# More sample keys and the masks loaded during the projection, prompt blocks merged in pairs on GpSimd, padded queries filled by three engines

**Trace summary.** One profiled execution on the slowest core, in us unless ns is written; L12 is line 12 of the kernel. 1 busy time (PEld: TensorE's weight loads), 2 busy tenths in 40 slices (PEclk: granted clock), 3 DMA queues, 4 the chain that ended last, 5 costly groups with the idle time before them and its releaser, 6 DMA issues.

```text
span 1350.2 us, 26544 instructions; the slowest of 8 cores (1338.7 to 1350.2 us)
## 1 busy us (share of the span) xinstructions
PE 1146.5 (85%) x7999; PEld 621.4 (46%) x7999; DVE 797.4 (59%) x1674; ACT 574.9 (43%) x1188; POOL 436.1 (32%) x623
## 2 busy tenths in 40 slices
PE   2498979999984566299999977999999999899990
PEld 1255746655552332144544443555555555444440
DVE  0175747878873585123555564766666666177776
ACT  0165534546664222213354543655555555222222
POOL 2243553343433333044312110232231210175551
PEclk9798989999997677599999988999999999999995
DMA  9833391200002899899614242456464340423221
GB/s 133 124 55 67 103 176 48 69 26 17 15 25 51 137 182 154 128 174 146 134 63 106 68 122 47 48 69 88 63 79 48 32 48 1 136 83 121 94 102 54
DMA packets 143498, 116.02 MB, mean 86 GB/s; under 512 B 62678, under 2 KB 127618, under 8 KB 143298
## 3 DMA queue, kind: packets, MB, share of 16 engines
q0 software_dynamic: 104880, 56.02, 33.8%
q1 hardware_dynamic: 38482, 58.32, 13.7%
HBM read 140.04 MB, written 30.27 MB: 126 GB/s over the span
## 4 chain that ended last, share of the span: by engine, by line
PE 49%; DVE 4%; issue 2%; DMA 2%; ACT 1%; DVEq 0%; POOL 0%; ACTq 0%; POOLq 0%
PE psum L1614 23%; PE psum L1631 11%; PE psum L1517 7%; PE psum L1546 4%; PE psum L1529 2%; DMA arena<-wg 2%; PE psum L1534 1%; DVE arena L1802 1%; DVE arena L1864 0%; PE psum L1578 0%; DVE arena L1775 0%; ACT arena L1756 0%; DVE arena L1877 0%; PE psum L1556 0%; DVE arena L1785 0%
## 5 line engine op out<-in xcount | busy, mean ns | idle before, releaser
L1614 PE MATMUL psum<-arena 128*128 128x424 bf16 (+1 forms) x1760 | 316.9, 343 | 1.3 <-DVE arena L1830 0.7
L1614 PEld LDWEIGHTS psum<-arena 128*128 128x128 bf16 x1760 | 172.6, 98 | 145.4 <-issue 5.0
L624 PE MATMUL psum<-arena 128*128 128x512 bf16 (+3 forms) x952 | 201.4, 363 | 15.9 <-DMA arena<-wN 9.3
L1631 PE MATMUL psum<-arena 128*128 128x512 bf16 (+1 forms) x748 | 163.5, 381 | 3.8 <-DVE arena L1830 2.7
L793 ACT ACTIVATE arena<-psum,arena 128x256 bf16<-128x256 f32 (+1 forms) x320 | 115.9, 445 | 109.6 <-DVE arena L710 61.1
L577 POOL TENSOR_TENSOR arena<-arena 128x512 bf16<-128x512 f32 (+3 forms) x85 | 93.7, 1104 | 186.6 <-DVE arena L734 146.0
L624 PEld LDWEIGHTS psum<-arena 128*128 128x128 bf16 (+1 forms) x952 | 102.9, 118 | 88.0 <-issue 29.5
L1517 PE MATMUL psum<-arena 128*128 128x512 bf16 (+1 forms) x640 | 124.6, 349 | 20.8 <-PEq L922 19.2
L1843 DVE SCALAR_TENSOR_TENSOR arena<-arena 128x424 f32<-128x424 f32 (+1 forms) x110 | 70.9, 644 | 95.5 <-ACT arena L1739 84.1
L1768 DVE TENSOR_TENSOR arena<-psum,arena 128x512 f32<-128x512 f32 (+1 forms) x80 | 44.2, 592 | 125.3 <-PE psum L1529 112.5
L1631 PEld LDWEIGHTS psum<-arena 128*128 128x128 bf16 (+1 forms) x748 | 73.8, 99 | 92.8 <-issue 6.8
(11 more groups left out here) (203 smaller groups left out, 1720.9 us busy)
## 6 DMA issues: line engine op xcount, KB each, us to landing
arena<-cb POOLq DMA_DIRECT2D x64, 256.0 KB, 14.1
arena<-wup POOLq DMA_DIRECT2D x44, 256.0 KB, 5.3
arena<-xp SPq DMA_DIRECT2D x16, 512.0 KB, 3.8
z_scr<-arena SPq DMA_DIRECT2D x16, 512.0 KB, 2.7
arena<-z_scr SPq DMA_DIRECT2D x16, 512.0 KB, 3.7
y_p<-arena SPq DMA_DIRECT2D x16, 512.0 KB, 2.7
o_scr<-arena SPq DMA_DIRECT2D x48, 132.0 KB, 1.8
arena<-o_scr SPq DMA_DIRECT2D x16, 396.0 KB, 8.5
```

Source lines behind the costliest of these rows:

```text
L624: ins = pe.matmul(w_bank(key, nn, 0, 0, n), jb["x"](kc), jb["W"][:, kc, c0:c0 + nn], start=(kc == 0), stop=(kc == 7))
L1614: ins = pe.matmul(bank(PB[c % 4] + part, TT_), wu[j % 3][:, kc, part * 128:(part + 1) * 128], hT[:, kc, t0:t0 + TT_], start=(kc == 0), sto ...
L1631: ins = pe.matmul(bank(b0 + hf, 512, 0, 0, n), gT[:, j, s0:s0 + n], Wd[:, j, hf * 512:(hf + 1) * 512], start=(j == 0), stop=(j == NJ - 1))
```

**Starting point.**

| what | value |
|---|---|
| median of 3 runs | 1353.12 us |
| profiled execution, its own time | 1351.71 us |
| its span, slowest core | 1350.2 us |
| busy PE, DVE, ACT, POOL | 85%, 59%, 43%, 32% |
| last matmul of `front`, first turn of `attn_sample` | 428.04, 431.17 us |
| first matmul after the padded queries | 446.66 us |
| first score of the dilated groups (use 6), last of all | 459.16, 536.59 us |
| loads of ca, cb1 and cb2/cb3 values issued | 519.76 to 527.9 us |
| loads of `Wbra` and `Wbrb` issued | 538.15, 538.88 us |
| last turn of `attn_sample`, first matmul of `mix_ffn` | 547.39, 567.10 us |
| DMA busy, slices of 7.5 us, from 300 to 450 us | 0 to 7 tenths |
| the same, from 450 to 555 us | 9 tenths or more in each |

**Task.**

```python
def _combine_groups(outs, lses):
    o = jnp.stack(outs)
    wts = jax.nn.softmax(jnp.stack(lses), axis=0)
    ob = jnp.sum(wts[..., None] * o.astype(jnp.float32), axis=0).astype(o.dtype)
    return ob.reshape(ob.shape[0], ob.shape[1], B_SLOTS * HEAD_DIM)

def _sample_mixer(x, cache_a, caches_b, ...):
    ...
    for g, ((win, dil), cache) in enumerate(zip(B_DIL, caches_b)):
        k_all = jnp.concatenate([cache[:, :, 0], kg_new], axis=1)
        v_all = jnp.concatenate([cache[:, :, 1], vg_new], axis=1)
        idx = ...  # the 128 strided positions of the window
        s = jnp.einsum('nqhd,nqjhd->nhqj', qb[:, :, hs], k_all[:, idx]) * SCALE
        p, lse = _softmax_lse(jnp.where(kp >= 0, s, NEG))
        outs.append(jnp.einsum('nhqj,nqjhd->nqhd', p, v_all[:, idx]))
        lses.append(lse.transpose(0, 2, 1))
    ob = _combine_groups(outs, lses)
```

**Change tried.** Seven more keys (`Kx`), four more places of the key ring (12 instead of 8) and the masks `smb` and `sinkr` are loaded in `front`, when space of its weights is free. In `attn_sample` the prompt blocks are handled in pairs: VectorE computes the weights of the merge, and GpSimd multiplies and adds. Of the padded queries GpSimd fills one half of `Qd`, ScalarE the other, and VectorE clears and fills `Qsp`. The remaining key loads stand behind certain merges in GpSimd's program; the values and branch weights stand behind the last, `Wbra` and `Wbrb` ahead of three quarters of the `Vd` loads. The order of the four shifts in `o_scr` changes too.

```diff
+        K.NX1, K.KR = 7, 12
+        K.d_kx = K.sem("d_kx")
+        K.d_kd = [K.sem("d_kd%d" % q) for q in range(K.KR)]
...
+        A.at(57 * 1024)
+        K.Kd += [A.alloc([4, 256], BF16) for _ in range(4)]
+        assert A.off <= K.OFF_VD
+        A.at(K.OFF_VD)
+        K.Kx = [A.alloc([4, 256], BF16) for _ in range(K.NX1)]
+        K.smb = A.alloc([1, 768], BF16)
+        K.sinkr = A.alloc([1, 4], F32)
...
+            def load_key(dst, i, sem):
+                src = I["cb2"] if i < NS else I["cb3"]
+                pool.dma_start(out=dst[:, :, :], in_=src[i % NS].rearrange("(m r) c -> m r c", r=(4 if i < NS else 16))[:, 0:4, 0:256]).then_inc(sem, 16)
...
                     for q in range(8):
-                        pool.dma_start(out=K.Kd[q][:, :, :], in_=I["cb2"][q].rearrange("(m r) c -> m r c", r=4)[:, 0:4, 0:256]).then_inc(K.d_kd[q], 16)
+                        load_key(K.Kd[q], K.NX1 + q, K.d_kd[q])
+                if (where[("N", 6)], 0) in sl["pieces"]:
+
+                    pool.wait_ge(p_m, piece_at[(where[("N", 4)], 0)])
+                    for q in range(K.NX1):
+                        load_key(K.Kx[q], q, K.d_kx)
+                    for q in range(8, K.KR):
+                        load_key(K.Kd[q], K.NX1 + q, K.d_kd[q])
+                    pool.dma_start(out=K.sinkr[:, 0, :], in_=I["sinkr"][:, :]).then_inc(K.d_m, 16)
+                    pool.dma_start(out=K.smb[:, 0, :], in_=I["smb"][:, :]).then_inc(K.d_m, 16)
...
-            for b in range(NB):
-                if b >= 4:
-                    sp.wait_ge(v_ob, b - 3)
-                sp.dma_start(out=Om[b % 4][:, :, :], in_=K.o_scr.rearrange("g n x -> n g x")[b * 128:(b + 1) * 128, :, :]).then_inc(d_om[b % 4], 16)
+            for m in range(NB // 2):
+                if m >= 2:
+                    sp.wait_ge(o_ob, m - 1)
+                for i in range(2):
+                    b = 2 * m + i
+                    sp.dma_start(out=Om[m % 2][:, 3 * i:3 * i + 3, :], in_=K.o_scr.rearrange("g n x -> n g x")[b * 128:(b + 1) * 128, :, :]).then_inc(d_om[m % 2], 16)
...
-            pool.dma_start(out=sinkr[:, 0, :], in_=I["sinkr"][:, :]).then_inc(d_m, 16)
-            pool.dma_start(out=smb[:, 0, :], in_=I["smb"][:, :]).then_inc(d_m, 16)
-            pool.memset(Qsp[:, :, :, :], 0.0)
             pool.memset(Qd[:, :, :], 0.0).then_inc(o_qz, 1)
-
             pool.wait_ge(o_qz, 1)
             for pc in range(10):
-                for j in range(2):
-                    p0 = j * 64
-                    pool.tensor_copy(out=Qd[p0:p0 + 64, pc, :].rearrange("p (g k j t) -> p g k j t", k=4, j=2, t=4)[:, :, :, j, :],
-                                     in_=QS[p0:p0 + 64, qch[pc], :].rearrange("p (k g t) -> p g k t", g=4, t=4)).then_inc(o_qs, 1)
-            for pc in range(10):
-                pool.wait_ge(o_qs, 20)
-                pool.tensor_copy(out=spread(pc), in_=Qd[:, pc, :].rearrange("p (g k x) -> p g k x", k=4, x=8)).then_inc(o_qs, 1)
+                pool.tensor_copy(out=Qd[0:64, pc, :].rearrange("p (g k j t) -> p g k j t", k=4, j=2, t=4)[:, :, :, 0, :],
+                                 in_=QS[0:64, qch[pc], :].rearrange("p (k g t) -> p g k t", g=4, t=4)).then_inc(o_qs, 1)
...
+            def merge(m):
+
+                o = Om[m % 2]
+                oh = o[:, :, 0:260].rearrange("p x (h d) -> p x h d", d=65)
+                ob_ = o[:, :, 0:260].rearrange("p (b g) (h d) -> p b g h d", g=3, d=65)
+                pool.wait_ge(v_g, 4 * m + 4)
+                pool.tensor_tensor(out=oh[:, :, :, 0:64], in0=oh[:, :, :, 0:64], in1=gw[m % 2][:, :, :].unsqueeze(3).to_broadcast([128, 6, 4, 64]), op=MUL).then_inc(o_g, 1)
+                pool.wait_ge(o_g, 2 * m + 1)
+                pool.tensor_tensor(out=ob_[:, :, 0, :, 0:64], in0=ob_[:, :, 0, :, 0:64], in1=ob_[:, :, 1, :, 0:64], op=ADD).then_inc(o_g, 1)
+                pool.wait_ge(o_g, 2 * m + 2)
+                if m >= 2:
+                    pool.wait_ge(p_kt, use[("M", m - 2)] + 1)
+                pool.tensor_tensor(out=ob[m % 2][:, :, :].rearrange("p b (h d) -> p b h d", d=64), in0=ob_[:, :, 0, :, 0:64], in1=ob_[:, :, 2, :, 0:64], op=ADD).then_inc(o_ob, 1)
+
+            first = NX1 + KR
+
+            behind = {2: range(first, first + 2), 3: range(first + 2, first + 4), 4: range(first + 4, first + 8), 5: range(first + 8, 2 * NS)}
+            for m in range(NB // 2):
+                merge(m)
+                for i in behind.get(m, ()):
+                    load_k(i)
             pool.dma_start(out=VA[:, :, :], in_=I["ca"].rearrange("n m c -> m n c")[:, :, 128:256]).then_inc(d_va, 16)
             pool.dma_start(out=V0[:, :, :], in_=I["cb1"].rearrange("n m c -> m n c")[:, :, 256:512]).then_inc(d_va, 16)
+
+            pool.wait_ge(p_sc, U_1 + 1)
             for n in range(VR):
                 for gi, (src, r_) in enumerate(((I["cb2"], 4), (I["cb3"], 16))):
                     pool.dma_start(out=Vd[n % VR][:, gi, :, :], in_=src[n].rearrange("(m r) c -> m r c", r=r_)[:, 0:4, 256:512]).then_inc(d_vd[n % VR], 16)
-
-            pool.wait_ge(p_sc, U_2)
-            pool.dma_start(out=K.Wbra[:, :, :], in_=I["wbra"].rearrange("(kc p) n -> p kc n", p=128)).then_inc(K.d_wbr, 16)
-            pool.dma_start(out=K.Wbrb[:, :, :], in_=I["wbrb"].rearrange("(kc p) n -> p kc n", p=128)).then_inc(K.d_wbr, 16)
+                if n == 0:
+
+                    pool.wait_ge(p_sc, U_2)
+                    pool.dma_start(out=K.Wbra[:, :, :], in_=I["wbra"].rearrange("(kc p) n -> p kc n", p=128)).then_inc(K.d_wbr, 16)
+                    pool.dma_start(out=K.Wbrb[:, :, :], in_=I["wbrb"].rearrange("(kc p) n -> p kc n", p=128)).then_inc(K.d_wbr, 16)
...
-            pe.wait_ge(o_qs, 30)
+            pe.wait_ge(o_qs, 10)
+            pe.wait_ge(a_qs, 10)
+            pe.wait_ge(v_qs, 10)
...
+            def group_sum(m):
+                x = m % 2
+                den = Om[x][:, :, 0:260].rearrange("p x (h d) -> p x h d", d=65)[:, :, :, 64]
+                dve.wait_ge(a_gx, m + 1)
+                if m >= 2:
+                    dve.wait_ge(o_g, 2 * (m - 2) + 1)
+                dve.tensor_tensor(out=gw[x][:, :, :], in0=ge[x][:, :, :], in1=den, op=MUL).then_inc(v_g, 1)
+                dve.wait_ge(v_g, 4 * m + 1)
+                dve.tensor_reduce(out=gd[:, :, :], in_=gw[x][:, :, :].rearrange("p (b g) h -> p b h g", g=3), axis=AX.X, op=ADD).then_inc(v_g, 1)
+                dve.wait_ge(v_g, 4 * m + 2)
+                dve.reciprocal(out=gd[:, :, :], in_=gd[:, :, :]).then_inc(v_g, 1)
+                dve.wait_ge(v_g, 4 * m + 3)
+                dve.tensor_tensor(out=gw[x][:, :, :].rearrange("p (b g) h -> p b g h", g=3), in0=ge[x][:, :, :].rearrange("p (b g) h -> p b g h", g=3),
+                                  in1=gd[:, :, :].unsqueeze(2).to_broadcast([128, 2, 3, 4]), op=MUL).then_inc(v_g, 1)
...
+            dve.memset(Qsp[:, :, :, :], 0.0).then_inc(v_qz, 1)
+            dve.wait_ge(v_qz, 1)
+            for pc in range(10):
+                dve.wait_ge(o_qs, pc + 1)
+                dve.wait_ge(a_qs, pc + 1)
+                dve.tensor_copy(out=spread(pc), in_=Qd[:, pc, :].rearrange("p (g k x) -> p g k x", k=4, x=8)).then_inc(v_qs, 1)
...
+                if u % 4 == 0 and u // 4 < NB // 2:
+                    group_weights(u // 4)
+                if u % 4 == 2 and (u - 2) // 4 < NB // 2:
+                    group_sum((u - 2) // 4)
...
+            act.wait_ge(o_qz, 1)
+            for pc in range(10):
+                act.copy(out=Qd[64:128, pc, :].rearrange("p (g k j t) -> p g k j t", k=4, j=2, t=4)[:, :, :, 1, :],
+                         in_=QS[64:128, qch[pc], :].rearrange("p (k g t) -> p g k t", g=4, t=4)).then_inc(a_qs, 1)
```

More of the change, by code:

```diff
@@ L148, in build @@
         K.d_ka, K.d_k0 = K.sem("d_ka"), K.sem("d_k0")
-        K.d_kd = [K.sem("d_kd%d" % q) for q in range(8)]
+        K.NX1, K.KR = 7, 12
+        K.d_kx = K.sem("d_kx")
+        K.d_kd = [K.sem("d_kd%d" % q) for q in range(K.KR)]
+        K.d_m = K.sem("d_m")
         A = K.A
@@ L156, in build @@
         K.OFF_P = A.off
+        K.OFF_OAT = (A.off + 63) // 64 * 64
         K.oaT = A.alloc([4, NT], BF16)
-        K.OFF_OBT = A.off
+        K.OFF_OBT = (A.off + 63) // 64 * 64
         K.obT = A.alloc([2, NT], BF16)
@@ L187, in build @@
         K.PTa = A.alloc([8, 128], BF16)
+        A.at(57 * 1024)
[5 more added lines that the diff above has]
+        K.sinkr = A.alloc([1, 4], F32)
+        assert A.off <= K.OFF_VD + 16 * 1024
         K.d_va = K.sem("d_va")
@@ L709, in shift @@
                         dve.wait_ge(d_os[q % 4], 16 * (q // 4))
-                    dve.tensor_scalar(out=Os[q % 4][:, 0, 260:264], in0=mx[:, 0, :], scalar1=SCALE, scalar2=None, op0=MUL).then_inc(v_nm, 1)
+                    dve.tensor_scalar(out=Os[q % 4][:, 0, 260:264].rearrange("p (c j) -> p j c", c=2), in0=mx[:, 0, :].rearrange("p (j c) -> p j c", j=2), scalar1=SCALE, scalar2=None, op0=MUL).then_inc(v_nm, 1)
             def empty_p(k):
@@ L792, in exps @@
```

(93 more changed lines are left out.)

12 lines of the change are left out of this document (removed).

**After the run.** Faster: a run takes 0.67% less time than it did.

The changed kernel took 1344.7 us in the median of 5 executions, the kernel before 1354.01 us beside it; the ratio is 0.9933 with a 95% interval of 0.9909 to 0.9958, so about 9 us faster. Of each five, one execution was disturbed, and the ratio leaves it out.

The account below looks back on a forecast made before the run. The prediction took TensorE's sample stage to be held by waits for padded queries, merged blocks and keys, and a DMA tail. Its terms, 9 + 12 - 7 - 1, were given as 13 to 15 us faster: 1338 us, range 1324 to 1352.

Parts of the forecast that it names:

- The sign: Whole kernel: faster, chance 0.82; within 0.3% 0.09; slower 0.09.
- the start: Start of the sample stage: about 9 of TensorE's 13.6 us wait for GpSimd's padded queries come back.
- the middle: Middle of the sample stage: fewer waits for merged blocks and keys, a pair every 9 us; gains 6 to 14 us.
- the tail: End of the sample stage: value loads start at the last merge, 36 to 40 us for them; gives back about 7 us.
- The term for the projection: Projection, ahead of the sample stage: issuing thirteen loads there costs about 1 us.
- its other reckoning: End of the sample stage: value loads take 36 to 40 us, an end near 551 us instead of 567.

**Why the prediction was right, and which of its terms were off.**

The prediction was 1338 us, 13 to 15 us faster, within 1324 to 1352; measured were about 9 us faster, 1344.7 us. The sign was right, and so were the mechanisms of the start, the middle and the tail of the sample stage. The term for the projection was mis-sized by 5 us. And the prediction did not see that what the merges win in the middle is given back in the tail.

**The main cause.** Two parts carry the gain, each worth about 8 us in the sample stage: eleven keys loaded early, and the padded queries filled by three engines with the masks already there. The stage is measured from its first matmul (the first turn) to the first matmul of the next stage (the first gate), in the median of the cores. With the early keys alone, one load per slot, the old kernel took 0.9938 of its time (0.9922 to 0.9954), and its sample stage 127.1 us instead of 135.2. With the fill alone undone, the changed kernel was no faster than the old one (1.0003, 0.9987 to 1.0019), and that stretch grew from 119.9 to 128.0 us. The two account for the stage: 135.2 - 8.1 - 8.1 = 119.0 us, and 119.9 were measured. Of the 15.3 us the projection took 6.0 back. A kernel with just these two parts was not run.

**The start (9 us expected, from three engines sharing the fill and masks already there).** 7.9 measured, and they reach the end, as the run with the fill undone shows. Of the 5.7 us that TensorE still waits there, VectorE's clearing of `Qsp` is 4.3.

**The middle (about 12 us expected, for merges off VectorE and keys off the DMA).** 15.4 us measured, and the steps held. No wait for keys is left (7.6 us before). The forecast had a pair every 9 us, 18 us for a buffer's round of load, weights and merge, against 10 us for four uses before; late in the stage two multiplies of one buffer began 18.0 us apart, with GpSimd's key loads in most of the gaps between the pairs. TensorE's mean granted clock in this stretch was 0.80 instead of 0.75 on the slowest cores; how much of the gain that is, no run separates.

What the merges win here does not reach the end of the stage. With the merge put back on VectorE, in pairs and with the same buffers, the kernel took 1347.5 us, 0.9944 of the old time (0.9924 to 0.9964), not to be told from the changed kernel's 0.9933: the scores ended 6.0 us later, but the value loads queued behind the merges were issued no later than in the changed kernel (71.6 us after the first product with padded queries, against 71.5). Two more kernels show the exchange: early keys with the old merges and value loads, and the changed kernel with the old fill. Both fill the padded queries the old way. From the one to the other, the stretch up to the last score shrinks by 10.0 us (85.3 to 75.3 us, from old to new merges), the first value load is issued 12.3 us later (59.0 to 71.3), and the stretch behind the last score grows by 11.1 us (25.6 to 36.7). So pairs on GpSimd, with the value loads queued behind them, gained nothing in the stage. No run issues those loads earlier with the merge kept on GpSimd.

The Trainium skill, GPSIMD Engine Reference, section 4.1, puts elementwise work of two inputs on VectorE, with GpSimd about two times slower. These traces agree roughly: 2.78 against 1.76 us for the multiply of a pair, 1.27 against 0.69 us for an add. The engine's speed was not what decided here, since the kernel with these operations on VectorE was not measurably faster.

**The tail (7 us lost expected, because the value loads start only at the last merge).** 7.5 us measured. The forecast counted 36 to 40 us for these loads; from the first of them to the next stage it was 40.9. The meeting at the end of the stage came only when the last load that GpSimd had issued was in: moving six value loads out of the stage brought the first gate 9.3 us closer to the first turn (110.6 us instead of 119.9). It did not pay, because TensorE then waited 16.4 us for values instead of 2.0, and the kernel took 1355.1 us. The transfers are wanted either way, and what counts is how early they start.

**The projection (1 us lost expected for issuing thirteen loads there, with no row behind it): the term that was mis-sized.** Issued in a row, the loads kept GpSimd from its rotary adds for 9.2 us, VectorE and ScalarE stopped behind it, and TensorE stood still for 4.7 us and then ran eight matmuls in 3.29 us instead of 1.89, at a mean granted clock of 0.56 instead of 1.00, near the lower of its two levels (1.2 and 2.4 GHz). The sample stage began 6.0 us later. With the same loads issued one per slot it began at 431.3 us instead of 436.1, so the burst is the cause. That kernel took 0.9911 of the old time (0.9888 to 0.9934), which lies too close to 0.9933 to say that all of the 5 us come back at the end; its sample stage was 3.3 us longer in the profiled execution, the slowest of its four, and why was not tried.

The Trainium skill, DMA: Bandwidth & Descriptors, section SWDGE vs HWDGE vs iDMA, says that a core of GpSimd computes the descriptors of the DMAs issued from there. The trace agrees as far as it shows: eleven loads of 256 KB in a row were 8.16 us of GpSimd's time, 0.74 us each.

**The sum.** The forecast's terms, 9 + 12 - 7 - 1, add up to 13 us; the 15 us behind its 1338 fit its other reckoning, a next stage that begins near 551 us instead of 567, less 1 us. It began at 556.0 us in the median of the cores, 566.3 before. By the medians of the cores, +6.0 in the projection, about -15.3 in the stage and +2.1 behind it give about -7; the slowest cores of the two profiled executions differ by 8.2 us (1342.0 and 1350.2), the timed medians by 9.3. The 2.1 us after the first gate were in no term of the prediction, and no run isolates them. That the time fell inside the range owes something to luck: the middle gave 3.4 us more than forecast, against the 5 us more that the projection cost.

**What to carry to other kernels.**

In a stage that lives on transfers, move bytes to where DMA has room (in the old kernel its busy share was 0.17 from 250 to 300 us, and 9 tenths or more from 450 to 555 us): eleven loads of 256 KB in the projection were worth more here than taking all merges off VectorE. Then ask what stands behind an engine's new work: loads queued in order behind the merges started 12.3 us later, and the scores ended 10.0 us earlier. And issue early loads one at a time, between the operations that others wait for, since each one costs the issuing engine its own time.

**What the runs showed of the hardware.**

- Clearing 128 x 5120 bf16 values took VectorE 4.33 us and GpSimd 4.38 us: moving that operation gained because the two engines then worked side by side, with GpSimd's clearing and copies of `Qd` (1.17 and 1.81 us) over by 439.4 us, before VectorE's 4.33 us ended at 441.9.
- The meeting at the end of a block followed the landing of the loads that GpSimd had issued: TensorE's last operation of the stage was over by 529.3 us in the changed kernel, and GpSimd was released at 557.5 us, 36 us after it began to issue its last six loads, which took up to 30.6 us to land. With six value loads moved out of the block, the next block began 9.3 us closer to its start.
- A row of DMA issues on GpSimd is not short against a matmul pipeline: 9.2 us for eleven keys and two masks held up three other engines, and TensorE stood still for 4.7 us.
